# One decoder step on eight cores: where four key copies, two turns of state powers and two squares stand

### What does this kernel compute?

```python
def swiglu(h, w_in, w_out):
    a, b = jnp.split(h @ w_in, 2, axis=-1)
    return (jax.nn.silu(a) * b) @ w_out

def decoder_layer(x, c, ...):
    mod = jax.nn.silu(c) @ w_ada + b_ada                      # nine shifts, scales, gates
    h = modulate(rmsnorm(x, norm_ffn1), sh1, sc1)
    x = x + 0.5 * g1 * swiglu(h, ffn1_w_in, ffn1_w_out)       # first feed-forward
    h = modulate(rmsnorm(x, norm_mix), sh2, sc2)
    u, q, k, v, g = jnp.split(h @ w_in_mix, IN_SPLITS, axis=-1)
    y_s5, h_re, h_im = s5_scan(u, lambda, dt, b, c, d, h0)    # diagonal complex state space
    s5_out = glu(gelu(y_s5) @ s5_w_glu)
    ret, s_new = retention_chunked(rotary(q), rotary(k), v, s0)
    ret_out = silu(g) * head_norm(ret)
    x = x + g2 * (concat([s5_out, ret_out]) @ w_out_mix)
    h = modulate(rmsnorm(x, norm_ffn2), sh3, sc3)
    return x + 0.5 * g3 * swiglu(h, ffn2_w_in, ffn2_w_out)    # second feed-forward, then a final norm
```

### What does the change do?

The four copies of the past keys, with their wait for `tok_ready`, stand ahead of `split_hi(PV)` on ScalarE. The first pair of turns of state powers moves from between the high and low passes of down chunk 2 to behind that chunk; the pairs of chunks 3 to 5 stay between the passes. Of the eight squares of the first norm, the sixth and the eighth are computed by VectorE, ahead of its copy to `x_g`, and counted on a semaphore of their own; TensorE's eight sums keep their order and wait for the matching one.

```diff
--- before.py
+++ after.py
@@ -261,7 +261,7 @@
         hid_hi_ready, hid_lo_ready = sem("hid_hi_ready"), sem("hid_lo_ready")
         sq_ready, sq_used, ssq_ready, ms_ready, root_ready, factor_ready, spread_ready = (sem(n) for n in (
             "sq_ready", "sq_used", "ssq_ready", "ms_ready", "root_ready", "factor_ready", "spread_ready"))
-        part_sums_ready = sem("part_sums_ready")
+        part_sums_ready, sq_odd = sem("part_sums_ready"), sem("sq_odd")
         x_ready, half_acc_ready, x_half_ready, sq_half_ready, nt_ready, h_hi_ready, h_lo_ready, hs_ready, hs_hi_ready, hs_lo_ready, nf_ready = (sem(n) for n in (
             "x_ready", "half_acc_ready", "x_half_ready", "sq_half_ready", "nt_ready", "h_hi_ready", "h_lo_ready", "hs_ready", "hs_hi_ready", "hs_lo_ready", "nf_ready"))
         eps_ready, shift_ready, s5_exp, s5_angle, s5_trig, pow_ready, table_ready = (sem(n) for n in (
@@ -575,6 +575,8 @@
 
             def square(j, m):
                 if j == 0:
+                    if m % 2 and m > 4:
+                        return
                     act.wait_ge(x_in[m // (DT // 2)], 16)
                     fn(xr[:, m], x[:, m], ACT.Square).then_inc(sq_ready, 1)
                     return
@@ -747,10 +749,10 @@
                 copy(u4[32 * t:32 * t + 32, :, t], own4(tok[3])[32 * t:32 * t + 32])
             copy(u_o[:], own4(tok[3])).then_inc(uo_ready, 1)
 
-            split_hi(PV)
             act.wait_ge(tok_ready, 3)
             for t in range(4):
                 copy(kt[:, t], key[t]).then_inc(kt_ready, 1)
+            split_hi(PV)
 
             def read_rotary(to, swapped_to, src):
 
@@ -864,7 +866,7 @@
                 return v.tensor_scalar(mod[:, g:g + DT], mod[:, g:g + DT], 0.5, None, ALU.mult)
 
             def sum_squares(j, m):
-                dve.wait_ge(sq_ready, DT * j + m + 1)
+                dve.wait_ge(sq_ready, DT * j + m - 1)
                 if m == 1:
                     tt(ssq[:], sq[0][:], sq[1][:], ALU.add).then_inc(sq_used, 2)
                 elif m > 1:
@@ -1020,6 +1022,8 @@
             dve.wait_ge(prm_in, 16)
             dve.wait_ge(x_in[0], 16)
             dve.wait_ge(x_in[1], 16)
+            for m in (DT - 3, DT - 1):
+                tt(xr[:, m], x[:, m], x[:, m], ALU.mult).then_inc(sq_odd, 1)
             st.mark(v.tensor_copy(x_g[:], x[:, :, 0:GB]))
             norm_factor(1, slice(0, 4))
             dve.wait_ge(spread_ready, 1)
@@ -1431,7 +1435,10 @@
 
             pe.wait_ge(prm_in, 16)
             for m in range(DT):
-                pe.wait_ge(sq_ready, m + 1)
+                if m % 2 and m > 4:
+                    pe.wait_ge(sq_odd, 1 if m == DT - 3 else 2)
+                else:
+                    pe.wait_ge(sq_ready, m + 1 if m <= 4 else 6)
                 q = m % 4
                 mm(tok[0][32 * q:32 * q + 32], prmv("mean")[:, 0:32], xr[:, m], start=(m < 4), stop=(m >= 4)).then_inc(sq_used, 1)
             pe.wait_ge(cs_ready, 1)
@@ -1546,7 +1553,9 @@
                 for m in range(DT if j == 0 else DT - 2):
                     unit(UNITS * j + 2 * HT + m, DOWN[j] + m, HT, down_w, hid,
                          ready=(lambda t, j=j: pe.wait_ge(hid_lo_ready, HT * j + t + 1)) if m == 0 else None,
-                         between=two(lam_turn, 2 * m - 4) if j and m >= 2 else None)
+                         between=two(lam_turn, 2 * m - 4) if j and m >= 3 else None)
+                    if j and m == 2:
+                        two(lam_turn, 0)()
 
             def half_unit(m, s, between=None):
                 n, c, cols = 2 * UNITS - DT + m, PROJ - DT + m, token_half(HALVES[s])
```

### Where does the old version spend its time?

The page is one execution under the profiler, slowest core; times in us unless marked ns, Lnnn a source line. Parts: engine busy times, 40 slices in busy tenths (PEclk is TensorE's granted clock), DMA queues, the critical chain, the costliest instruction groups (busy, mean ns, idle before and its releaser), DMA issues.

```text
span 663.6 us, 9858 instructions; the slowest of 8 cores (651.3 to 663.6 us)
## 1 busy us (share of the span) xinstructions
PE 627.2 (95%) x3943; PEld 467.7 (70%) x3943; DVE 482.3 (73%) x776; ACT 206.8 (31%) x285; POOL 206.4 (31%) x278
## 2 busy tenths in 40 slices
PE   4799899999999999999999899999989989999995
PEld 1457687888888778887888688887777976323554
DVE  0656999999699899999998657557798735003493
ACT  5414234313211122231312444574040401003372
POOL 0000003999999999996000000160000000000000
PEclk9999899999999999999999999999989979999987
DMA  8997455669555756563746123312494894999920
GB/s 252 337 346 261 152 196 185 222 222 284 202 205 217 275 203 250 190 259 126 275 160 222 70 87 108 127 33 96 133 310 161 276 360 163 316 324 343 360 115 20
DMA packets 21821, 140.11 MB, mean 211 GB/s; under 512 B 2448, under 2 KB 3728, under 8 KB 7440
## 3 DMA queue, kind: packets, MB, share of 16 engines
q1 hardware_dynamic: 21776, 139.49, 60.3%
HBM read 138.58 MB, written 0.90 MB: 210 GB/s over the span
## 4 chain that ended last, share of the span: by engine, by line
PE 44%; DVE 28%; DMA 12%; issue 11%; ACT 4%; SPq 1%; DVEq 0%; POOLq 0%; POOL 0%; ACTq 0%
DVE pn L846 15%; PE acc L1613 8%; PE acc L1819 7%; PE acc L1421 6%; DVE wlo L1032 6%; DMA ada_pe<-in_ada_pe 4%; PE acc L1426 4%; PE acc L1674 3%; DMA raw<-in_down 3%; PE acc L1850 3%; DMA more<-in_down 2%; PE acc L1558 2%; ACT whi L562 2%; DVE h L1070 1%; DVE hid L1074 1%
## 5 line engine op out<-in xcount | busy, mean ns | idle before, releaser
L846 DVE SCALAR_TENSOR_TENSOR pn<-ada,c_row 128x1024 f32<-128x1024 f32 x144 | 182.9, 1270 | 6.1 <-ACT c_row L648 2.6
L1421 PE MATMUL acc<-hl,whi 128*128 128x512 f32 x640 | 157.9, 399 | 2.9 <-ACT whi L562 2.9
L1421 PEld LDWEIGHTS acc<-hl,whi 128*128 128x128 f32 x640 | 121.4, 190 | 33.3 <-ACT whi L562 3.7
L1032 DVE TENSOR_TENSOR wlo<-raw,whi 128x2048 fp32r<-128x2048 f32 (+2 forms) x40 | 81.3, 2033 | 10.2 <-ACT whi L562 9.5
L562 ACT ACTIVATE whi<-raw 128x2048 fp32r<-128x2048 f32 (+2 forms) x43 | 71.6, 1667 | 54.2 <-DMA raw<-in_down 43.9
L1426 PE MATMUL acc<-hl,wlo 128*128 128x512 f32 x304 | 77.6, 397 | 0.3 <-DVE wlo L1032 0.2
L1421 PE MATMUL acc<-hid,whi 128*128 128x512 f32 x308 | 74.5, 397 | 0.4 <-ACT whi L562 0.4
L1421 PEld LDWEIGHTS acc<-hid,whi 128*128 128x128 f32 x308 | 57.9, 188 | 15.0 <-ACT whi L562 0.9
L1426 PEld LDWEIGHTS acc<-hl,wlo 128*128 128x128 f32 x304 | 57.1, 188 | 14.9 <-DVE wlo L1032 1.1
L562 ACT ACTIVATE hid<-h 128x512 fp32r<-128x512 f32 x22 | 13.9, 632 | 165.9 <-DVE h L1070 165.9
L543 POOL TENSOR_TENSOR hl<-h,hl 128x256 fp32r<-128x256 f32 (+1 forms) x16 | 12.6, 787 | 124.0 <-ACT hl L562 123.8
(11 more groups left out here) (356 smaller groups left out, 942.7 us busy)
## 6 DMA issues: line engine op xcount, KB each, us to landing
ada<-in_ada SPq DMA_DIRECT2D x36, 1024.0 KB, 5.9
raw<-in_up SPq DMA_DIRECT2D x26, 1024.0 KB, 8.6
raw<-in_down SPq DMA_DIRECT2D x16, 704.0 KB, 6.5
ada_pe<-in_ada_pe SPq DMA_DIRECT2D x8, 1024.0 KB, 27.7
raw<-in_proj SPq DMA_DIRECT2D x8, 1024.0 KB, 4.9
late<-in_up SPq DMA_DIRECT2D x7, 1024.0 KB, 12.8
raw<-in_down SPq DMA_DIRECT2D x4, 1024.0 KB, 12.7
late<-in_down SPq DMA_DIRECT2D x4, 1024.0 KB, 17.5
```

The lines of the kernel that those rows point to most:

```text
L846: ins = stt(out=junk, in0=ada[i % 2][:, k], scalar=1.0, in1=c_row[:, c], op0=ALU.mult, op1=ALU.mult, accum_out=mod[:, ADA_DVE[2 * i + k], ...
L1032: tt(low(c)[:, at:n], buffer(c)[:, at:n], high(c)[:, at:n].bitcast(F32), ALU.subtract).then_inc(lo_ready, 1)
L1421: mm(bank(n), w_of(whi[c % HI], t), rhs[:, t, part], start=(t == 0 and part == 0), stop=False)
```

### How fast was the old version?

| | |
|---|---|
| time, median of 3 runs | 667.08 us (665.06 to 668.6) |
| the profiled execution's own time | 665.38 us |
| its span, slowest core (7) | 663.6 us |
| spans of the eight cores | 651.3 to 663.6 us |
| mean granted TensorE clock by core | 0.979 (core 7) to 0.994 (core 3) |
| moved by DMA, core 7 | 140.11 MB, mean 211 GB/s |

### Faster or slower?

Faster: a run takes 0.76% less time than it did.

The changed kernel took 660.74 us (median of 5 runs, 658.71 to 661.94) against 667.08 us; the ratio is 0.9924 [0.9905, 0.9944], so 5.1 us less, 3.7 to 6.3 by the interval. The forecast was 660.0 us, from a gain of 7.1. The time lies within 0.7 us of it; the gain by the ratio is some 2 us short of the sum. The ratios leave out executions in which two or more cores ran at a mean clock of 0.96 or less; the medians count every execution.

What follows compares the result with a forecast made beforehand. TensorE, busy 95% of the span, was taken as the bound, with its waits and lower clock as costs. Core 7's 3.98 + 3.1 + 0 = 7.1 us gave 667.08 - 7.1 = 660.0 us; own range 657.5 to 662, overall 657 to 665.5.

Steps and rivals of the forecast that it cites:

- The turns: First state-power turns moved behind down chunk 2: chunk 3 begins 3.98 us earlier on core 7, 2.3 on core 4.
- the second pair: Second pair of state-power turns, at chunk 3: its reads end before TensorE wants them, margin some 0.6 us.
- The copies: Past-key copies ahead of the value split: value projection starts 3.1 us earlier on core 7, 1.8 on core 4.
- The low split: VectorE's low split of the value chunk, ahead of the value projection: begins about 0.35 us later.
- VectorE's later state output: VectorE late by 0.7 us at the state output, falling on its rotations: counted 0, 0.7 kept as an end.
- The squares: Two first-norm squares on VectorE: last square up to 0.8 us earlier, hidden by two transfers, so value 0.
- The sum: Whole kernel: 7.1 us gained on core 7, 4.1 on core 4, both ending together; forecast chance 0.56.
- The lower clock falls elsewhere: First rival, TensorE: waits go but low-clock stretches begin elsewhere; core 7 keeps 4.1 us, median 663.0; chance 0.25.
- a low clock in another window of the slowest core: Sign in the changed profile, in windows away from the changed places, that would prove the sum wrong.
- the two starts that should not move: First stage: ScalarE's split at 27.64 and TensorE's modulation tile at 32.20, both waiting for transfers, stay unmoved.
- Absorbed: Second rival, last stage: its weights lead and TensorE waits later; 0 to 2 us remain, 665 to 667; chance 0.14.
- Slower: Third rival, chunk 3's turns: the wait moves to the second pair, up to 670.3 us; chance 0.05.

Runs made afterwards that it cites:

- copies-only: The kernel before with only the four past-key copies moved ahead of the first value chunk's split: 664.51 us against 664.68, ratio 0.9992.
- filled wait: The kernel before with nine extra unused matmuls ahead of the first turns, where TensorE had been idle: 663.49 us against 665.49, ratio 0.9968.
- squares only: The kernel before with only the sixth and eighth square of the first norm on VectorE: 664.88 us against 664.68, ratio 0.9994.
- two copies, the split, two copies: The changed kernel with the value chunk's split moved between the second and third key copy: 658.87 us against 664.68 before, ratio 0.991.

### Why the prediction came out as it did

**The turns** were sized right. Core 7 gained 4.06 us there (3.98 in the sum), core 4 2.54 (2.3); the second pair doesn't wait, and what runs on behind loses 0.09. Alone the step gave 3.3 us, the mean of the cores being 12.01 - 8.52 - 0.09 = 3.4.

**The copies** were sized right for the two cores they were read from: 491.23 - 481.61 against 6.56 is 3.06 us on core 7 (3.1 in the sum), and 1.63 on core 4 (1.8). The low split is 0.33 us late (0.35), and the value projection waits 0.46 us (0.5 or less). VectorE's later state output cost nothing that shows: from the state output on core 7 takes as long as before. But the step was wrong as a term of the kernel's time: 3.1 us is core 7 of one execution, whose query projection ran at the lower clock as on 2 of 32 cores, and 1.8 is a core whose chunk landed late. Where it lands early the step loses 0.3. By the mean it is worth 1.0 us, and alone it showed 0.5 (a loss of 0.6 to a gain of 1.6).

**The squares** at 0 held: 0.9994. The last square came 0.8 us earlier, the most that the prediction gave it, and both transfers behind it were still waited for.

**The sum** failed in its first sentence on the cores: "What the time gains is what both of them gain." The slowest core of the next execution is another one, or the same with other waits in its first stages. In the copies-only profile core 6 was last, not by either place but by a last stage 2.5 to 5 us longer than the others' (104.7 us from the state's store to the end, against 99.6 to 102.2). The means of the eight cores of before and after give 3.4 for the turns and 0.9 for the copies (up to the state output), 4.3 together, inside the measured 3.7 to 6.3; 7.1 is outside. The three parts alone add up to 4.2 (3.3, 0.5 and 0.4). That the median still came out within 0.7 us is in part luck. The 667.08 from which the sum was taken lies high: 667.08 x 0.9924 is 662.0, 1.3 above the measured median, and on two other chips the same kernel took 664.68 and 665.49.

**The rivals.** "The lower clock falls elsewhere" is refuted for the turns: no core has either stretch now, and the filled wait shows that the first is set off by its pause. That the second is set off by the wait at the keys isn't shown. Outside the two places the lower clock did not grow: summed over windows of 2 us as length times (1 - granted clock), 8.0 us a core are missing there in the eight kernels with the new turns, 8.5 in before, copies only and squares only. On core 7 a lower stretch did stand elsewhere, at 32 to 36 us, but that lies ahead of both places and can't be what they pushed away. Among the prediction's own signs of being wrong a low clock in another window of the slowest core did come, and the two starts that should not move did (27.64 to 27.92, 32.20 to 33.27): the first stages differ from one execution to the next, here by 2.46 us at chunk 2's start on core 7. "Absorbed" fell: the state's store moved by 4.4 us, and the end by 4.7; over the eight cores the stretch from the state output to the end is 147.2 us before and 147.5 after. "Slower" fell: chunk 3's turns don't wait.

### What carries over to other kernels?

Size a step on every core of the profile and take the mean, and check first how often the costly pattern occurs; the slowest core collects rare events, and a gain read from it alone can be read too large (here 7.1 us against a mean of 4.3). A wait that depends on when a transfer lands has a price for landing early as well: order the consumer so that neither case waits (here two copies, the split, two copies), or make the landing early. A short pause of TensorE can cost two thirds as much again behind it, in matmuls at the lower clock (1.53 us behind 2.23).

### What did the runs show of the hardware?

- A TensorE pause of 2.1 us, between stretches in which it was fully busy, was followed by matmuls at the lower clock on 14 of 24 cores, and nine useless matmuls in the pause removed that on eight of eight.
- The same value chunk needed 5.3 us from issue to landing on core 1 of before and 7.3 on core 4, all eight cores loading at once; on every core of that execution it is issued 6.67 us ahead of the last own-input matmuls, so that spread alone decides which core waits at the keys.
- With the squares on VectorE a stretch at the lower clock in the first 60 us stood on 13 of 56 cores, without them on 2 of 40. Cores of one execution are not independent, the time shows no cost, and why it is so was not tried.
